# GpSimd finishes five output norms, TensorE adds the scaled residual, and the last gate block is handed over in parts

### What is the reference?

```python
def peer_block(x, w_pq, sub_keys, expert_u, expert_v):
    ...                                   # top-16 experts of 8 heads -> experts, g
    act = gelu(einsum('nhkd,nd->nhk', expert_u[experts], x))
    return einsum('nhk,nhkd->nd', g * act, expert_v[experts])

hp = layer_norm(DN_ALPHA * hp + peer(hp, ...), ln2_g, ln2_b)
hs = layer_norm(DN_ALPHA * hs + peer(hs, ...), ln2_g, ln2_b)
```

### Which lines change?

- VectorE stops short of the last two steps of five of the six output norms (scaling by the reciprocal root, adding the bias); GpSimd does them. GpSimd also adds the partial sums of tile 0 and of the quarter tile. The three norms in the last eight blocks come one step later.
- Six fp32 products put alpha times the residual into the sums ahead of the first `down`; the pass over PSUM goes, and the statistics read PSUM. The last `down` goes tile by tile in the order 3, 4, 2 and signals each.
- The last chunk of gates is stored in two parts. ScalarE waits for the first (a quarter of the bytes) before it rounds hidden values, and for the rest before it rounds `u`. The first value block is rounded after the gates. The loads of early activations are issued behind the store of the eighth chunk instead of ahead of it.
- In the early sweep the add of a fetched row moves ahead of the low parts. In the sample attention the eight dots of a step are placed 2, 2, 2, 2 instead of 3, 3, 2.

```diff
-U_BACK = 3
+U_BACK = 2
-        LN_AT = (3, 4, 5)
+        VH1 = 3 * D // CH
+        LN_AT = (4, 5, 6)
...
 # SyncE, the loop over chunks of gates
                 if c == (T[TI - 1] - S0) // CH + 1:
                     sp.wait_ge(s["oh2_done"], (T[TI - 1] - S0) // 4 + 1)
                     load_v(0, 0)
                     load_u(HS // 2 + 1, 1)
-                    sp.dma_start(lnv, ln2).then_inc(s["ln2_in"], 16)
-                    for n in range(2):
-                        sp.wait_ge(eo_out[n], 8 * HS)
-                    load_early_a(0)
-                    load_early_a(1)
+                    sp.dma_start(lnv, ln2).then_inc(s["ln_in"], 16)
...
+                if c == NCH - 1:
+                    sp.dma_start(rows[:, VH1 * CH:], part[:, VH1 * CH:]).then_inc(s["gs_tail"], 16)
+                    sp.dma_start(rows[:, 0:VH1 * CH], part[:, 0:VH1 * CH]).then_inc(gs_in[staged(c)], 16)
+                else:
+                    sp.dma_start(rows, part).then_inc(gs_in[staged(c)], 16)
+                if c == (T[TI - 1] - S0) // CH + 1:
+                    for n in range(2):
+                        sp.wait_ge(eo_out[n], 8 * HS)
+                    load_early_a(0)
+                    load_early_a(1)
...
 # TensorE
-                for i in GROUPS[1]:
+                for i in FINAL[3:] if final else GROUPS[1]:
...
+            def residuals():
+                for i in GROUPS[1]:
+                    r = R[i]
+                    for half in range(2):
+                        nc.tensor.matmul(ps[0:2 * r if i == ST else r, 2 * slot(i) + half, :],
+                                         scaled_ident[0:r, 0:2 * r if i == ST else r],
+                                         hid[0:r, i, half * 512:(half + 1) * 512], start=True, stop=False, skip_group_check=True)
...
             pe.wait_ge(s["ea_done"], HS)
+            residuals()
...
 # ScalarE
-                        if q == (NCH - 1) * CH // 4:
-                            round_v((0, 0), 16, None)
...
+            round_v((0, 0), 16, None)
             round_hidden(0, 1, None)
-            act.wait_ge(gs_in[0], stored(0, NCH))
+            act.wait_ge(s["gs_tail"], 16)
             for b in range(HS):
...
+                    if b + 3 == HS:
+                        act.wait_ge(gs_in[0], stored(0, NCH))
...
 # GpSimd, behind its last fetch
+            pool.wait_ge(s["acc_in"], 64)
+            nc.gpsimd.tensor_tensor(hid[0:NF, 0, :], hid[0:NF, 0, :], halves[0:NF, :], ALU.add).then_inc(s["sum_step"], 1)
+            for c, part in enumerate(quarters):
+                if c:
+                    pool.wait_ge(s["sum_step"], 1 + c)
+                nc.gpsimd.tensor_tensor(xq[0:NV, :], xq[0:NV, :], part[0:NV, :], ALU.add).then_inc(s["sum_step"], 1)
+            for n, i in enumerate(FINAL[:-1]):
+                row = xq if i == QUARTERS else hid[:, i, :]
+                k = TI if i == QUARTERS else i
+                pool.wait_ge(s["ln_scaled"], n + 1)
+                nc.gpsimd.tensor_scalar(row, row, rstd[:, k:k + 1], None, ALU.mult).then_inc(s["sum_step"], 1)
+                pool.wait_ge(s["sum_step"], 5 + n)
+                nc.gpsimd.tensor_tensor(row, row, lnv[:, 1, :], ALU.add).then_inc(s["ln_done"], 1)
...
 # VectorE
+            def norm_scaled(row, i, n, x=None):
+                x = row if x is None else x
+                r = row.shape[0]
+                variance(x)
+                v.scalar_tensor_tensor(row, x, mv2[0:r, 0:1], lnv[0:r, 0, :], ALU.subtract, ALU.mult)
+                dve.wait_ge(s["std_ready"], n + 1)
+                v.reciprocal(rstd[0:r, i:i + 1], rstd[0:r, i:i + 1]).then_inc(s["ln_scaled"], 1)
...
                     if samples and b < SB and odd:
+                        dots(at, at + U_BACK)
+                        at += U_BACK
                         sm_gaps(b)
...
                         sm_divide(b)
-                        dots(at, at + each - 2 * U_BACK)
-                        at += each - 2 * U_BACK
+                        dots(at, at + each - 3 * U_BACK)
+                        at += each - 3 * U_BACK
...
+            v.tensor_scalar(scaled_ident, ident, ALPHA, None, ALU.mult)
             onehots(TI - 1, 0, 32)
...
 # the early sweep
                     low_u((m // 2 % 2, m % 2), m + 1)
+                early_add(b)
                 low_hidden(a % 2, a + 1)
                 low_v((a // 2 % 2, a % 2), a + 1)
...
-                early_add(b)
...
 # the last three norms
             for n, i in enumerate(FINAL[3:]):
                 r = R[i]
-                dve.wait_ge(s["y_ps"], NK + (i == ST))
-                for half in range(2):
-                    seg = hid[0:r, i, half * 512:(half + 1) * 512]
-                    ins = v.scalar_tensor_tensor(seg, seg, ALPHA, ps[0:r, 2 * slot(i) + half, :], ALU.mult, ALU.add)
-                step(ins)
-                layer_norm(hid[:, i, :], i, 2 * TI + 3 + n)
+                dve.wait_ge(s["y_ps"], NK + n + (i == ST))
+                y = ps[0:r, 2 * slot(i):2 * slot(i) + 2, :].rearrange("p a d -> p (a d)")
+                if i == ST:
+                    dve.wait_ge(s["ln_done"], 2 * TI + 3 + n)
+                    layer_norm(hid[0:r, i, :], i, 2 * TI + 3 + n, y)
+                else:
+                    norm_scaled(hid[0:r, i, :], i, 2 * TI + 3 + n, y)
```

More of the change, by code:

```diff
@@ L143, in build @@
         ident, iota, ones = const("ident"), const("iota"), const("ones")
+        scaled_ident = const("ltc")
         smask = const("smask", SB, NS, rows=NS)
@@ L342, in build @@
         s = {n: sem(n) for n in (
-            "zeroed x0_in x1_in x_in ident_in consts_in ln_in ln1_in ln2_in w_in0 w_in1 uk_in qb_in ct_in sk_in "
+            "zeroed x0_in x1_in x_in ident_in consts_in ln_in w_in0 w_in1 wq_in ct_in sk_in "
             "dve_step act_step var_ready std_ready ln_done ht_ps ht_done z_ps z_done ssq_ready rms_std tok_done tt_ps tt_done "
@@ L352, in build @@
             "r_in0 r_in1 r_in2 r_in3 r_in4 r_in5 f_done dots_done gg_done "
-            "tr_ps tr_done oh1_done oh2_done gm_ps ev_done gs_in0 gs_in1 "
-            "early_in0 early_in1 es_ps ea_done eo_out0 eo_out1 u_in0 u_in1 v_in0 v_in1 g_in0 g_in1 xh_done xl_done uh_done ul_done vh_done vl_done s_ps a_done hd_done hh_done hl_done "
+            "tr_ps tr_done oh1_done oh2_done gm_ps ev_done gs_in0 gs_in1 gs_tail "
+            "early_in0 early_in1 es_ps ea_done eo_out0 eo_out1 u_in0 u_in1 v_in0 v_in1 g_in0 g_in1 xh_done xl_done ln_scaled sum_step uh_done ul_done vh_done vl_done s_ps a_done hd_done hh_done hl_done "
             "y_ps yh_done acc_in out_tok out_state out_y").split()}
@@ L485, in _ @@
             chunk(2)
-            sp.dma_start(wuk, w_uk).then_inc(s["uk_in"], 16)
-            sp.dma_start(wuv, w_uv).then_inc(s["uk_in"], 16)
-            sp.dma_start(wqb, w_qb).then_inc(s["qb_in"], 16)
+            sp.dma_start(wuk, w_uk).then_inc(s["wq_in"], 16)
+            sp.dma_start(wuv, w_uv).then_inc(s["wq_in"], 16)
+            sp.dma_start(wqb, w_qb).then_inc(s["wq_in"], 16)
             chunk(3)
@@ L492, in _ @@
             sp.wait_ge(s["ln_done"], TI)
-            sp.dma_start(lnv, ln1).then_inc(s["ln1_in"], 16)
+            sp.dma_start(lnv, ln1).then_inc(s["ln_in"], 16)
             chunk(5)
@@ L589, in _ @@
             for c in range(NCH):
-                for b in range(HS_GAP + HS_TURN, HS):
-                    if EARLY_AT[b] // (CH // 4) == c:
-                        store_early(b)
                 if c == (T[TI - 1] - S0) // CH + 1:
@@ L596, in _ @@
                     load_u(HS // 2 + 1, 1)
-                    sp.dma_start(lnv, ln2).then_inc(s["ln2_in"], 16)
-                    for n in range(2):
-                        sp.wait_ge(eo_out[n], 8 * HS)
-                    load_early_a(0)
-                    load_early_a(1)
+                    sp.dma_start(lnv, ln2).then_inc(s["ln_in"], 16)
+                for b in range(HS_GAP + HS_TURN, HS):
+                    if EARLY_AT[b] // (CH // 4) == c:
+                        store_early(b)
                 if c == NCH - 1:
@@ L607, in _ @@
                 sp.wait_ge(s["ev_done"], CH // 4 * (c + 1))
-                sp.dma_start(gates[c * NK:(c + 1) * NK, :], stage[staged(c)].rearrange("p e t -> p (e t)")).then_inc(gs_in[staged(c)], 16)
+                rows, part = gates[c * NK:(c + 1) * NK, :], stage[staged(c)].rearrange("p e t -> p (e t)")
+                if c == NCH - 1:
[8 more added lines that the diff above has]
+                    load_early_a(1)
             load_v(1, 1)
@@ L611, in _ @@
                 sp.wait_ge(gs_in[n], stored(n, NCH))
+            sp.wait_ge(s["gs_tail"], 16)
             for b in range(HS):
@@ L717, in queries @@
                 pe.wait_ge(s["z_done"], z_end(1, 2 if m0 == 0 else 3) if g else z_at(0, 4, 0) + 1)
-                pe.wait_ge(s["qb_in"], 16 * (g + 1))
-                pe.wait_ge(s["uk_in"], 32)
+                pe.wait_ge(s["wq_in"], 16 * (g + 3))
                 nt = len(GROUPS[g])
```

(63 more changed lines are left out.)

### What does the profiler show before the change?

One profiled execution on the slowest core, in us unless ns is written; L12 is line 12 of the kernel. 1 busy time (PEld: TensorE's weight loads), 2 busy tenths in 40 slices (PEclk: granted clock), 3 DMA queues, 4 the chain that ended last, 5 costly groups with the idle time before them and its releaser, 6 DMA issues.

```text
span 1942.1 us, 26326 instructions
## 1 busy us (share of the span) xinstructions
PE 1772.6 (91%) x8673; PEld 1355.0 (70%) x8673; DVE 1509.4 (78%) x3499; ACT 628.0 (32%) x1094; POOL 613.1 (32%) x454
## 2 busy tenths in 40 slices
PE   6998899878988898999787899999999999999994
PEld 3655584334576645666676668888888888888883
DVE  4125348667847667999986888999999999999987
ACT  1332121322311201124455334333333343334333
POOL 0000001066630165100000124555555555655630
PEclk9999899966755698999888999999999999999997
DMA  7521324299952497434248889999999999999981
GB/s 283 200 90 44 123 110 169 65 314 321 335 174 73 159 334 273 184 118 172 106 166 318 315 300 358 389 382 384 374 392 404 375 389 389 391 379 394 387 296 46
DMA packets 159767, 508.69 MB, mean 262 GB/s; under 512 B 15248, under 2 KB 76224, under 8 KB 138176
## 3 DMA queue, kind: packets, MB, share of 16 engines
q1 hardware_dynamic: 95168, 272.73, 38.3%
q0 software_dynamic: 64512, 234.91, 31.9%
HBM read 474.69 MB, written 31.45 MB: 261 GB/s over the span
## 4 chain that ended last, share of the span: by engine, by line
PE 55%; DVE 24%; DMA 9%; issue 6%; ACT 3%; POOL 2%; DVEq 0%; SPq 0%; ACTq 0%
PE ps L1109 12%; PE ps L1093 11%; PE ps L1039 6%; PE ps L691 6%; DMA lo<-vr,lo 4%; DVE lo L2183 3%; DMA lo<-ur,lo 3%; PE ps L1080 2%; POOL lo L1613 2%; PE ps L1055 2%; PE ps L804 2%; DVE lo L1756 2%; PE ps L777 1%; PE ps L1001 1%; DVE ul L2152 1%
## 5 line engine op out<-in xcount | busy, mean ns | idle before, releaser
L1613 POOL DMA_INDIRECT lo<-ur,lo x224 | 312.7, 1396 | 733.3 <-DVE lo L2119 320.7
L1613 POOL DMA_INDIRECT lo<-vr,lo x224 | 296.8, 1325 | 523.8 <-DVE lo L2191 318.4
L1109 PE MATMUL ps<-vh,hx 128*128 128x512 f32 x768 | 242.7, 397 | 22.9 <-DVE vl L2156 19.0
L1093 PE MATMUL ps<-xh,uh 128*128 128x320 f32 x832 | 258.0, 310 | 0.0
L1093 PE MATMUL ps<-xl,uh 128*128 128x320 f32 x832 | 257.2, 309 | 0.0
L1093 PE MATMUL ps<-xh,ul 128*128 128x320 f32 x832 | 256.9, 309 | 0.0
L1215 ACT ACTIVATE hi<-ps 128x512 f32<-128x512 f32 (+11 forms) x251 | 146.7, 626 | 310.1 <-PE ps L1039 107.5
L1109 PE MATMUL ps<-vl,hx 128*128 128x512 f32 (+1 forms) x768 | 239.8, 394 | 0.0
L2183 DVE SCALAR_TENSOR_TENSOR lo<-lo 128x1024 f32<-128x1024 f32 x168 | 215.2, 1281 | 16.3 <-DMA lo<-vr,lo 5.4
L1109 PEld LDWEIGHTS ps<-vh,hx 128*128 128x128 f32 x768 | 139.7, 190 | 60.1 <-issue 32.6
L2156 DVE TENSOR_TENSOR vl<-hi,vh 128x1024 fp32r<-128x1024 f32 x128 | 156.2, 1220 | 22.1 <-ACT vh L1215 19.2
(11 more groups left out here) (413 smaller groups left out, 2844.3 us busy)
## 6 DMA issues: line engine op xcount, KB each, us to landing
hi<-ev SPq DMA_DIRECT2D x64, 1024.0 KB, 7.4
hi<-wts SPq DMA_DIRECT2D x22, 2048.0 KB, 7.7
hi<-eu SPq DMA_DIRECT2D x38, 1024.0 KB, 10.9
lo<-eu SPq DMA_DIRECT2D x26, 1024.0 KB, 15.1
gates<-hi SPq DMA_DIRECT2D x10, 2048.0 KB, 7.8
hi<-gates SPq DMA_DIRECT2D x30, 640.0 KB, 12.7
lo<-cache SPq DMA_DIRECT2D x64, 144.0 KB
hi<-cache SPq DMA_DIRECT2D x64, 144.0 KB, 4.2
```

The lines of the kernel that those rows point to most:

```text
L1093: last = nc.tensor.matmul(ps[:, 6 + p, 0:GW[1]], a[p][:, k * 128:(k + 1) * 128], b[:, k, :], start=(k == 0 and b is xh and a is uh), stop= ...
L1109: last = nc.tensor.matmul(ps[m, 2 * slot(i) + half, :], a, b[p][:, half * 512:(half + 1) * 512], start=(first and n == 0), stop=(final and ...
L1613: nc.gpsimd.indirect_dma_start(ring[n % RING], None, table, bass.IndirectOffsetOnAxis(idxs[:, i, k:k + 1], 0)).then_inc(r_in[n % RING], 16)
```

### How long did it take before?

| | |
|---|---|
| median of 3 runs | 1945.46 us (1941.26 to 1945.68) |
| profiled execution | 1943.93 us, span 1942.1 us |
| TensorE busy | 1772.6 us (91%) |
| VectorE busy | 1509.4 us (78%) |
| ScalarE busy | 628.0 us (32%) |
| GpSimd busy | 613.1 us (32%), all but 3.8 us of it indirect DMAs |
| TensorE busy 1000 to 1050, 1050 to 1100, 1100 to 1150 us | 37.58, 38.87, 45.11 us |
| TensorE busy 1250 to 1895 us | all of it |
| VectorE busy 1895 to 1905, 1905 to 1915, 1915 to 1925, 1925 to 1935 us | 9.83, 8.94, 4.87, 9.79 us |

### Did it help?

Change in run time: -1.2%.

| | before | after |
|---|---|---|
| median | 1945.57 us (1941.26 to 1947.73, 4 runs) | 1919.41 us (1914.99 to 1930.78, 4 runs) |
| profiled execution, span | 1942.1 us | 1918.3 us |
| TensorE busy | 1772.6 us | 1762.3 us |
| GpSimd busy | 613.1 us | 648.1 us |

The ratio after to before is 0.988, 95% interval 0.984 to 0.9919: faster by 1.2%, and between 0.8 and 1.6% by the interval. The two medians differ by 26 us, the two profiled spans by 23.8 us.

The account below looks back on a forecast made before the run. TensorE never idles after about 1157 us, so that part's start and the end behind it count. Handover 3 + 2, sweep 8, end 6 + 5 sum to 24 us: 1945.5 to 1921 us, range 1910 to 1933.

Parts of the forecast that it names:

- Dots in the sample attention: In the attention: the fetches placed elsewhere there were counted as nothing.
- First wait for the gates' store: Handover: a store issued ahead of the early activations' loads takes about 3 us off ScalarE's wait of 8.21 us.
- Split last store less residual products and later rounding: Handover: waiting for a quarter of the last store saves about 3 us, less 1 us or more; 2 us net.
- The term that was too small: Handover: six residual products on TensorE's path and the later rounding of the first value block give back 1 us or more.
- The sweep: Early experts: the add ahead of the low parts cuts a block from 4.31 to about 3.7 us; 8 us counted.
- The reserve because of a DMA share of 0.94 at 334 GB/s: Early sweep: some twenty blocks would give 12 us, but for the DMA share only 8 us were counted.
- The end: Last blocks: about 6 us from relieving VectorE; norms behind the products: five passes of 1.28 us fewer, net 5 us.
- The failed step: Last blocks: without adds of partial sums and each norm's last pass VectorE keeps up; about 6 us.
- the forecast's slow side: End: GpSimd takes over 10 us per norm, half-clock residual products cost another 5 us; about 1955 us, slower 0.03.

### Why was the prediction right in its sum and wrong in its parts?

The forecast was 1921 us with a range of 1910 to 1933 us; the kernel takes 1919.41 us. The sum of 24 us fits the 23.8 us by which the two profiled spans differ, but that is luck: what the attention gave, counted as nothing, was 12.6 us, what the end gave, counted as 11 us, was -0.8 us, and the two cancel.

**The main cause of the gain.** It lies in three reorderings ahead of the loop (the blocks with both `up` and `down` products; the sweep ahead of it makes the `down` products of the 24 blocks whose `up` came earlier). Undone one at a time, each against the changed kernel's 1919.41 us: the eight dots of a sample placed 3, 3, 2 again give 1933.43 us (14.0 us longer), the add of a fetched row put behind the low parts again gives 1929.8 us (10.4 us), and the early loads put ahead of the eighth store of gates again gives 1927.13 us (7.7 us). By the stages of single profiles these parts are worth 12.6, 6.7 and 7.3 us; the shares are rough. The intervals of the last two overlap the changed kernel's, and what shows these parts is the stage that each acts in: the sample stage of the attention takes 132.4 and 136.5 us with the old placement and 121.6 to 127.8 us in six profiles with the new, a block of the sweep 4.31 against 3.67 us, and the gate products 171.1 and 171.2 us against 163.8 to 164.2 us.

**Dots in the sample attention, counted as nothing: wrong.** The first gate product starts at 869.2 us instead of 881.8 us. TensorE waited 20.5 us in all for one short step of VectorE that stood behind a batch of three dots (products of a fetched row with the hidden values, 1.2 us each); with two dots ahead of it 3.5 us are left, while 12.2 us turn up at another step, and with the old placement restored it was 26.8 us. The last dot of the batch often waited for its own row: VectorE's waits for fetched rows there were 12.1 us before, 6.2 us after and 14.0 us with the old placement restored. Not all of the 12.6 us is this: 7.8 us lie in the sample stage, and 4.8 us behind it, where the two profiles ran at a granted clock of 0.59 and 0.64. The prediction did not look at the waits of this stage at all, though VectorE had a chain there that TensorE waited for.

**First wait for the gates' store, forecast 3 us: right mechanism, too small.** ScalarE's wait fell from 8.21 to 3.12 us and the gate products took 163.9 instead of 171.2 us, so the term is 7.3 us in that stage. With the early loads issued ahead of the store again it took 171.1 us. Behind the gates about 2 us or more are paid back: the first `down` product comes 8.8 to 10.9 us after the last gate product with the later loads, 6.4 us with the earlier ones.

**Split last store less residual products and later rounding, forecast 2 us net: not seen.** The wait for the store fell from 5.86 to 2.18 us, as forecast. But the first `down` product came 8.9 us behind the last gate product instead of 4.2 us. With the add in its old place and all else changed, the way from the last gate product to the first `up` took 106.8 us, 2.1 us more than before the change; kernels with like code differ by 5.9 us in it, so the sign stays open. The term that was too small is the residual products, at 1 us or more with the later rounding: they took 5.6 us at a granted clock of 1.00, 7.26 us in the changed kernel, and 8.96 us at 0.59 to 0.60 in three others. But they mostly fill a wait: without them TensorE stood 8.49 us at that place for the first hidden block, and the kernel took 1930.44 us. The first hidden block is ready 3.9 us behind the last gate product before the change, about 8 us behind it with the changed order, and 5.5 us behind it with only the early loads issued ahead of the store again. So the later loads open a part of that wait; whether the later rounding opens the rest was not tried alone.

**The sweep, forecast 8 us: right within what single profiles tell.** A block takes 3.67 us instead of 4.31 us, and the add's place is worth 6.7 us by the trace of the kernel with the add moved back, 5 to 11 us with the spread of like kernels. The reserve because of a DMA share of 0.94 at 334 GB/s did not bind: over the sweep 355 GB/s went through at a share of 0.97.

**The end, forecast 6 us inside the last blocks and 5 us behind them: wrong.** From the last `up` to the finish it takes 41.8 us instead of 41.0 us. The failed step is that VectorE without sums and last passes keeps TensorE fed. GpSimd needs 2.85 us for the scaling and 2.34 us for the bias where VectorE needed one pass of 1.28 us, and while it adds two SBUF tiles, an operation of VectorE with two inputs from SBUF that starts after it stands until GpSimd's is over: a subtraction of 1.22 us took 3.41 us, and TensorE waited 5.97 us for it, as long as before. Behind the products GpSimd works without a gap and VectorE waits 8.19 us for it. With all of it given back to VectorE and the rest of the change kept, the end took 35.7 us and the kernel 1916.09 us; its interval overlaps the changed kernel's, and the 6.1 us are read from the trace. Reading the statistics from PSUM was a gain: a norm took 4.22 us there, 5.56 us before. GpSimd's part of a norm took 5.2 us, about half of the 10 us that the forecast's slow side named, and already that took back the whole gain of the end.

The Trainium skill ("GPSIMD Engine Reference", Specifications) says that GpSimd's SBUF interfaces are shared with VectorE, with contention where a VectorE instruction has two SBUF inputs. The trace agrees: 3.41 us instead of 1.22 us with two SBUF inputs, 1.27 us with one of them in PSUM, and statistics, which read one tensor, unchanged at 1.28 us.

### What carries over to other kernels?

Cut a long program into stages by the first and last start of a few lines before you sum a forecast, and look at the waits of every stage that the diff touches, also of the one that it touches by two numbers: here the placement of dots, which take 1.2 us each and may wait for a fetched row besides, ahead of a short step on another engine's path was worth more than the new tail. Before work moves to an engine that has not yet done that kind of work, price it as slower than where it was, and ask what both engines read: here an operation with one input in PSUM and one in SBUF ran beside GpSimd's add at full speed, and one with two SBUF tiles did not. And a total that fits says nothing of its terms.

### What did the runs show of the hardware?

- Where both have two SBUF inputs, VectorE and GpSimd do not slow each other evenly, they take turns. VectorE's subtraction from 1888.45 us ends at 1888.45 + 3.41 = 1891.86 us, which is 1.09 us after GpSimd's pass ended (1888.43 + 2.34 = 1890.77 us). In the kernel without residual products the pass of 3.31 us ends at 1913.56 us, again 1.09 us after GpSimd's end at 1912.47 us. It goes the other way too: where VectorE's subtraction or first pass came first, VectorE took its usual 1.2 to 1.3 us and GpSimd's add 3.3 to 3.5 us instead of 2.34 us.
- GpSimd's scaling by a column holds VectorE for a short time only. VectorE's product of 128x320, 0.49 us alone, took 1.24 us when it began 0.21 us behind the scaling and 0.73 us when it began 0.73 us behind it, and ended 1.45 or 1.46 us after the scaling's start both times; the subtraction of 128x256 behind it took its usual 0.42 us while the scaling of 2.85 us still ran.
- GpSimd's multiplication by a column took longer than its sum of two tiles: 2.84 to 2.86 us against 2.34 us for 128x1024 fp32. Adds of 32 rows took no less than those of 128: three in 9.32 us, 3.1 us each, with VectorE busy beside them.
- Six fp32 products of 512 columns took 5.61 us at a granted clock of 1.00 and 8.96 us at 0.59.
- Single executions drift by up to 15 us ahead of the gates with the same code there. One step of it goes with the granted clock. Three profiles of the new placement have 0.64 between 540 and 600 us and need about 81 us from the last sample to the new states of the samples; the other three have 0.59 and need about 86 us, as both profiles with the old placement do. What makes an execution take one way or the other was not tried.
